# Attention scores and PV products run across attention cores, with the adaLN blocks as hooks between them (8 cores)

## The chip, the cores and the metric

The kernel runs on all 8 cores of one Trainium2 chip. Every core executes the same program on its own share of the tokens, and no core waits for another. The metric is the device time of the slowest core in microseconds (us). Each core has TensorE (PE, matmuls; PEld are its weight loads), VectorE (DVE), ScalarE (ACT), GpSimd (POOL) and SyncE (SP), which issue in order and meet through semaphores, and 16 DMA engines.

## The reference, cut to what matters

Two layers of a diffusion backbone. Layer 0 has windowed grouped-query attention with a sink logit per head, layer 1 a Conformer convolution module; each is followed by a squared-ReLU MLP. Every sub-layer is modulated by adaLN (shift, scale and gate from SiLU(cond) through a linear map with 6 x 1024 outputs per layer). Only the attention and the adaLN maps are touched here:

```python
def context_attention(q, k, v, sink):        # prompt tokens: 32 sequences of 256
    s = jnp.einsum('bqhgd,bshd->bhgqs', qg, k) * ATTN_SCALE
    p = softmax(concat([s, sink]))[..., :-1]
    o = jnp.einsum('bhgqs,bshd->bqhgd', p, v)
def latent_window_attention(q, k, v, k_ctx, v_ctx, sink):   # sample tokens: 2 of 4096
    # a block of 128 queries sees its own block, the one before and the one behind
    # (masked to +-128 tokens) and 256 context keys, in one softmax with the sink
...
def modulation(cond, w, b):
    m = (jax.nn.silu(cond) @ w + b)[..., None, :]
    return jnp.split(m, N_MOD, axis=-1)
```

There are 16 heads of 64 in 4 groups that share a key and value head.

## The kernel before, in words

A core handles 1024 prompt tokens (phase 0, `run_phase(0)`), then 1056 sample tokens (phase 1, `run_phase(1)`). Features lie on the partitions, tokens along the free axis. The program is written once in order; `op()` (line 181) puts every instruction on its engine's list, and works out its waits from the cells of SBUF and the banks of PSUM that it reads and writes. So the order of calls is the order on each engine. Every recorded operation has the line number L59 in the profile, since it is issued through one helper; DMAs have L204.

**Attention.** `attn_core` treats one attention core: one group of 4 heads (j), one block of nqw queries, and a list of key tiles of 128 (`ktiles`). For every tile `scores(ti)` issues four matmuls (64 rows deep, nqw columns) into a pair of PSUM banks from SC_PAIRS, and one ACTIVATE Exp that writes 128 x 4*nqw to one of six buffers PT; a tile with a mask is then multiplied by it on POOL. `pv(ti)` issues one matmul with 4*nqw columns that adds to the bank `po`; the V operand is widened by 64 columns of ones, so that rows 64 to 127 of `po` hold the sums of the softmax. `po` comes from `bank("st")`, which alternates between banks 4 and 5. Up to three tiles' scores are issued, then PV and further scores alternate, all within the attention core.

**Normalisation.** `attn_norm` (line 636) adds the sink on DVE (64x512), takes Ln and Exp with scale -1 on ACT (two ACTIVATEs of 64x512, the reciprocal), and multiplies on DVE in two halves (64x256) into H. It is deferred by one attention core through `attn_pending`: the normalisation of core c-1 is issued after the last PV of core c. `attn_flush` issues what is left.

**Phase 0** has 32 attention cores (4 sequences, 4 groups, 2 query halves) of two tiles each, nqw = 128, no masks. **Phase 1** has 10 blocks of queries times 4 groups, five tiles each, of which the first and the third have masks; the first and the last block have 16 queries, the other eight 128.

**adaLN.** `ada(0, [b])` computes 1024 of the 6144 outputs for both conditionings: 8 groups of 8 matmuls (128x128 weights, 2 columns) into the "mm" banks 0 to 3, each group followed by one DVE TENSOR_SCALAR of 128x2. Blocks 0 and 1 come at the start of the program. Blocks 2 to 5 stand ahead of the four sequences of the phase-0 attention. At its end each block releases its weight slot.

**The weight ring.** Four slots of 1024x1024 bf16. `need` takes the next piece, `release` frees its slot and `prefetch` issues the load of the next piece at once, as two DMAs of 1024 KB each on POOL's queue. Around the change the order is ada0_0, ada0_1, wq, wk, wv, ada0_2 to ada0_5, wo, w1_0_0, w2_0_0, w1_0_1, w2_0_1 and so on.

After the attention come the output projection (`wo`) with layer norm and preparation of H, and then the MLP, whose work items run over four blocks f and the token tiles.

Of the kernel before, what the change touches and what calls it, by code (L numbers as in the profile page):

```python
# [72 lines left out]
class Sched:  # L73
# [107 lines left out]
    def op(self, eng, fn, reads=(), writes=(), inc=True):  # L181
        e = self.eng[eng]
        reads, writes = self._flat(reads), self._flat(writes)
        waits = self._waits(e, self._deps(reads, writes, own=e.stream.idx))
        st = e.stream
        val = st.val + 1
        if inc:
            st.val = val
        e.pending_noinc = not inc
        e.ops.append((waits, _eager(fn), (st.sem, 1) if inc else None))  # L190
        self._record(st, val, reads, writes)
# [66 lines left out]
def build_program():  # L258
# [40 lines left out]
    def vcol(name, i=0):  # L299
        o = VOFF[name] + i  # L300
        return VEC.ap[:, o:o + 1]
# [7 lines left out]
    def bank(pool, width=512):  # L309
        st = bank_rr[pool]  # L310
        b = st[1][st[0] % len(st[1])]
        st[0] += 1
        return S.psum(b, width)
# [25 lines left out]
    def need(name):  # L339
        rs = ring_state  # L340
        i = rs["use"]
        assert rs["order"][i] == name, (rs["order"][i], name)
        while rs["next_load"] <= i:
            assert rs["free"], ("ring full", name)
            ring_issue()
        rs["use"] += 1
        return rs["slot_of"][i][0]

    def release(slot):
        si = [k for k in range(4) if RING[k] is slot][0]  # L350
        assert si not in ring_state["free"]
        ring_state["free"].append(si)
        prefetch()
# [11 lines left out]
    def ada(l, blocks=range(6)):  # L365
        for j in blocks:
            slot = need(f"ada{l}_{j}")
            for m in range(8):
                ps = bank("mm", 2)
                for kc in range(8):  # L370
                    op("pe", lambda h, ps=ps, slot=slot, m=m, kc=kc: h.matmul(
                        ps.ap, slot.ap[:, kc, m * 128:(m + 1) * 128], SILUC.ap[:, kc, :], start=(kc == 0), stop=(kc == 7)),
                        reads=[slot, SILUC], writes=[ps], inc=(kc == 7))
                op("dve", lambda h, ps=ps, l=l, j=j, m=m: h.tensor_scalar(
                    MODS.ap[:, l, j * 8 + m, :], ps.ap, vcol(f"ada_b{l}", j * 8 + m), None, ALU.add),
                    reads=[ps, VEC], writes=[MODS])
            release(slot)
# [197 lines left out]
    attn_pending = []  # L575
# [2 lines left out]
    scp_rr = [0]  # L578
    SC_PAIRS = [(0, 1), (2, 3), (6, 7)]

    def attn_core(B, j, qcol, nqw, ocol, ktiles):
        po = bank("st", 4 * nqw)
        nk = len(ktiles)
        ptvs = []

        def scores(ti):
            kfn, va_ap, va_v, mask = ktiles[ti]
            pi = pt_rr[0] % 6
            pt_rr[0] += 1
            ptv = B["PT"].v(pi, 0, 4 * nqw)  # L590
            ptvs.append(ptv)
            b0, b1 = SC_PAIRS[scp_rr[0] % 3]
            scp_rr[0] += 1
            pss = [S.psum(b0, 2 * nqw), S.psum(b1, 2 * nqw)]
            for half in range(2):
                ps = pss[half]
                k_ap, k_v = kfn(half)
                for gi in range(2):
                    hd = 4 * j + GORD[half * 2 + gi]
                    c = hd // 2  # L600
                    assert hd % 2 == half
                    op("pe", lambda h, ps=ps, gi=gi, c=c, half=half, k_ap=k_ap: h.matmul(
                        ps.ap[:, gi * nqw:(gi + 1) * nqw], k_ap, B["Q"].ap[half * 64:(half + 1) * 64, c, qcol:qcol + nqw],
                        start=True, stop=True),
                        reads=[k_v, B["Q"].v(c, qcol, nqw)], writes=[ps], inc=(gi == 1))
            src = S.ps[:, b0 * 512:(b0 + 2) * 512].rearrange("p (b n) -> p b n", b=2)[:, :, 0:2 * nqw]
            dst = ptv.ap.rearrange("p (b n) -> p b n", b=2)
            op("act", lambda h, src=src, dst=dst: h.activation(dst, src, AF.Exp, scale=SCALE), reads=pss, writes=[ptv])
            if mask is not None:
                mv, mq0 = mask  # L610
                m_ap = MASKS.ap[:, mv, :].rearrange("p (g q) -> p g q", g=4)[:, :, mq0:mq0 + nqw]
                p_ap = ptv.ap.rearrange("p (g q) -> p g q", g=4)
                op("pool", lambda h, p_ap=p_ap, m_ap=m_ap: h.tensor_tensor(p_ap, p_ap, m_ap, ALU.mult),
                   reads=[ptv, MASKS], writes=[ptv])

        def pv(ti):
            kfn, va_ap, va_v, mask = ktiles[ti]
            ptv = ptvs[ti]
            op("pe", lambda h, ptv=ptv, va_ap=va_ap, ti=ti: h.matmul(po.ap, va_ap, ptv.ap, start=(ti == 0), stop=(ti == nk - 1)),
               reads=[va_v, ptv], writes=[po], inc=(ti == nk - 1))  # L620

        for ti in range(min(3, nk)):
            scores(ti)
        for ti in range(nk):
            pv(ti)
            if ti + 3 < nk:
                scores(ti + 3)
        attn_pending.append(lambda: attn_norm(B, j, nqw, ocol, po))
        if len(attn_pending) > 1:
            attn_pending.pop(0)()  # L630

    def attn_flush():
        while attn_pending:
            attn_pending.pop(0)()

    def attn_norm(B, j, nqw, ocol, po):
        rec = B["REC"].cols((rec_rr[0] % 2) * 512, 4 * nqw)
        rec_rr[0] += 1
        eo = VOFF["es"] + 4 * j
        es_b = VEC.ap[64:128, eo:eo + 4].unsqueeze(2).to_broadcast([64, 4, nqw])  # L640
        r3 = rec.ap[64:128, :].rearrange("p (g q) -> p g q", g=4)
        op("dve", lambda h: h.tensor_tensor(r3, po.ap[64:128, :].rearrange("p (g q) -> p g q", g=4), es_b, ALU.add),
           reads=[po, VEC], writes=[rec])
        op("act", lambda h: h.activation(rec.ap[64:128, :], rec.ap[64:128, :], AF.Ln), reads=[rec], writes=[rec])
        op("act", lambda h: h.activation(rec.ap[64:128, :], rec.ap[64:128, :], AF.Exp, scale=-1.0), reads=[rec], writes=[rec])
        for half in range(2):
            sl = slice(half * 2 * nqw, (half + 1) * 2 * nqw)
            op("dve", lambda h, half=half, sl=sl: h.tensor_tensor(
                H.ap[half * 64:(half + 1) * 64, 2 * j:2 * j + 2, ocol:ocol + nqw],
                po.ap[0:64, sl].rearrange("p (g q) -> p g q", g=2),  # L650
                rec.ap[64:128, sl].rearrange("p (g q) -> p g q", g=2), ALU.mult),
                reads=[po, rec], writes=[H.v(2 * j, ocol, nqw), H.v(2 * j + 1, ocol, nqw)])
# [13 lines left out]
    def va_view(B, blk, j):  # L666
        va = B["VA"]
        lo = va.lo + (blk * 4 + j) * 128 * 2
        return va.ap[:, blk, j, :], V("sb", lo, lo + 256, None)
# [94 lines left out]
    def run_phase(ph):  # L764
# [15 lines left out]
        B = attn_bufs(T_, 8 if ph == 0 else 12, ph == 1)  # L780
# [6 lines left out]
        if ph == 0:  # L787
# [18 lines left out]
            dma("sp", kPo, KOUT.ap[0:64, :, :], reads=[KOUT])  # L806
            dma("sp", vPo, VOUT.ap, reads=[VOUT])
            for s in range(4):
                ada(0, [2 + s])
                for j in range(4):  # L810
                    kts = []
                    for kt in range(2):
                        col = s * 256 + kt * 128
                        kfn = (lambda half, col=col, j=j: (B["KT"].ap[half * 64:(half + 1) * 64, j, col:col + 128], B["KT"].v(j, col, 128)))
                        va_ap, va_v = va_view(B, s * 2 + kt, j)
                        kts.append((kfn, va_ap, va_v, None))
                    for qh in range(2):
                        attn_core(B, j, s * 256 + qh * 128, 128, s * 256 + qh * 128, kts)
            coef(0, cond, 0, 0, 1, 2, None, None, None, part="g")
        else:  # L820
            XHT = S.alloc([8, 512], F32, at=XBASE)
# [61 lines left out]
            for (e, qcol, nqw, mq0) in qblocks:  # L883
                for j in range(4):
                    mprev = 2 if e == 2 else 0
                    mnext = 3 if e == 9 else 1
                    kts = [loc_tile(e - 1, j, (mprev, mq0)), loc_tile(e, j, None), loc_tile(e + 1, j, (mnext, mq0))] + ctx_tiles(j)
                    attn_core(B, j, qcol, nqw, qcol, kts)
        attn_flush()
        def fin(sub_next, t):  # L890
            layer_norm(R, t[0], t[1], LN_TMP)
            prep(sub_next, cond, t[0], t[1])
# [194 lines left out]
```

How the kernel before makes its waits and increments, by code:

```python
                def body(h):  # L218
                    for waits, fn, inc in e.ops:
                        for sem, val in waits:
                            h.wait_ge(sem, val)
                        if fn is not None:
                            ins = fn(h)
                            if inc is not None:
                                ins.then_inc(inc[0], inc[1])
```

## Time and profile before

| | us |
|---|---|
| two timed runs | 2459.3 and 2554.2 |
| their median | 2506.8 |
| profiled execution, slowest core | 2465.2 |
| its span from first to last instruction | 2463.7 |
| busy, PE / DVE / ACT / POOL | 1854.7 (75%) / 1082.8 (44%) / 959.2 (39%) / 219.4 (9%) |
| DMA | 146.75 MB moved, mean 60 GB/s |

The span and the profiled time differ by 1.5 us, which lies around the program. Busy shares are averages over stages with different limits. "PEclk" is the TensorE clock granted, as a share of 2.4 GHz. In a timeline a row gives start, duration, engine, line, operation, written and read tensor, shapes and count of a merged run of instructions, and in brackets the idle time ahead of it and what ended that.

### The profile page before, as it was taken

To read this page: it belongs to the slowest core of one execution; us is meant where nothing else is said; L and a number is where in the kernel's file an instruction comes from. 1 tells how busy PE (TensorE), PEld (TensorE's weight loads), DVE (VectorE), ACT (ScalarE), POOL (GpSimd) and SP (SyncE) were. 2 spreads that over 40 slices of the span, in tenths; PEclk is the share of its full clock that TensorE was granted. 3 is DMA by queue.
4 is the path that set the end of the run, shared out by engine and by line. 5 is a ranking of instruction groups with operands and counts; after the bars stand their busy time and mean duration, and the time that the engine had idled before them with its cause. 6 is when DMAs were issued, how large, how long until landed. Compare 5 with 4: busy or idle time off the path is not lost.

```text
span 2463.7 us, 34330 instructions; the slowest of 8 cores (2437.2 to 2463.7 us)
## 1 busy us (share of the span) xinstructions
PE 1854.7 (75%) x10752; PEld 966.8 (39%) x10872; DVE 1082.8 (44%) x2108; ACT 959.2 (39%) x1746; POOL 219.4 (9%) x316
## 2 busy tenths in 40 slices
PE   0574679897799459997497565679985997649994
PEld 0232234443377224443364222346653543214442
DVE  1234554345433554445432222654456234564445
ACT  0356431115244752115402666532244244652225
POOL 1000000000000100000134333000000001000000
PEclk9875789899899679999698555889997999769997
DMA  9687358864040022444404300104423120012401
GB/s 178 110 148 127 44 75 102 118 85 77 15 69 25 24 34 35 69 71 93 115 1 78 60 1 1 35 4 81 84 40 69 25 46 1 1 34 50 88 1 69
DMA packets 41086, 146.75 MB, mean 60 GB/s; under 512 B 3344, under 2 KB 20880, under 8 KB 27408
## 3 DMA queue, kind: packets, MB, share of 16 engines
q0 software_dynamic: 30608, 121.51, 30.8%
q1 hardware_dynamic: 10304, 23.04, 3.0%
q8 instruction: 95, 1.56, 0.3%
q14 instruction: 79, 0.65, 0.1%
HBM read 255.56 MB, written 10.49 MB: 108 GB/s over the span
## 4 chain that ended last, share of the span: by engine, by line
PE 62%; DVE 13%; ACT 8%; issue 6%; DMA 4%; another core or an unknown queue 3%; POOL 3%; DVEq 0%; ACTq 0%; POOLq 0%; SPq 0%
PE psarena L59 62%; DVE arena L59 13%; ACT arena L59 7%; DMA arena<-W 3%; POOL arena L59 3%; DMA arena<-xH 1%; ACT L59 1%; DVEq L221 0%; DMA yP<-arena 0%; ACTq L221 0%; POOL arena L204 0%; DMA arena<-cT 0%; POOLq L221 0%; SPq L204 0%
## 5 line engine op out<-in xcount | busy, mean ns | idle before, releaser
L59 PE MATMUL psarena<-arena 128*128 128x512 bf16 (+5 forms) x10752 | 1854.7, 334 | 586.6 <-ACT arena L59 287.1
L59 PEld LDWEIGHTS psarena<-arena 128*128 128x128 bf16 (+1 forms) x10872 | 966.8, 102 | 1474.0 <-issue 789.1
L59 DVE SCALAR_TENSOR_TENSOR arena<-psarena,arena 128x512 f32<-128x512 f32 (+5 forms) x730 | 488.3, 677 | 654.5 <-PE psarena L59 375.8
L59 ACT ACTIVATE arena<-arena 128x512 bf16<-128x512 f32 (+9 forms) x1062 | 559.3, 557 | 430.2 <-DVE arena L59 190.8
L59 ACT ACTIVATE arena<-psarena,arena 128x512 f32<-128x512 f32 (+1 forms) x328 | 208.0, 638 | 742.4 <-PE psarena L59 556.0
L59 ACT ACTIVATE arena<-psarena 128x512 bf16<-128x512 f32 (+5 forms) x334 | 165.0, 531 | 303.6 <-PE psarena L59 220.4
L59 DVE TENSOR_TENSOR arena<-psarena,arena 64x256 bf16<-64x256 f32 (+5 forms) x304 | 146.9, 484 | 297.1 <-ACT arena L59 203.3
L59 DVE TENSOR_TENSOR arena<-arena 128x512 f32<-128x512 f32 (+3 forms) x440 | 228.9, 554 | 59.4 <-ACT arena L59 37.5
L204 POOL DMA_DIRECT2D arena<-W x118 | 68.0, 585 | 1603.3 <-PE psarena L59 1601.9
L59 DVE TENSOR_SCALAR arena<-arena 128x128 bf16<-128x128 f32 (+4 forms) x422 | 136.0, 359 | 157.8 <-PE psarena L59 100.6
L59 POOL TENSOR_TENSOR arena<-arena 128x512 bf16<-128x512 bf16 (+3 forms) x124 | 116.4, 953 | 225.6 <-ACT arena L59 132.4
L59 DVE TENSOR_SCALAR arena<-psarena,arena 128x2 f32<-128x2 f32 (+2 forms) x144 | 45.6, 335 | 115.3 <-PE psarena L59 106.4
L59 POOL CAST arena<-arena 128x256 bf16<-128x256 f32 x64 | 27.7, 469 | 253.4 <-DVE arena L59 232.0
L59 ACT ACT_TABLE_LOAD x22 | 28.2, 1283 | 19.6 <-DVE arena L59 15.0
L59 DVE TENSOR_SCALAR arena<-psarena 128x512 f32<-128x512 f32 (+2 forms) x26 | 14.8, 569 | 44.3 <-PE psarena L59 44.3
L59 DVE COPY arena<-psarena 64x512 f32<-64x512 f32 (+1 forms) x16 | 8.8, 554 | 35.6 <-ACT arena L59 35.6
L59 DVE MEMSET arena<- 128x8 f32 (+4 forms) x8 | 15.3, 1908 | 5.2 <-issue 3.6
L59 POOL MEMSET arena<- 128x2048 bf16 (+2 forms) x3 | 5.1, 1715 | 24.3 <-ACT arena L59 21.4
L59 DVE COPY arena<-arena 128x8 f32<-128x8 f32 x12 | 4.0, 334 | 1.4 <-DVE arena L59 0.3
L59 DVE SCALAR_TENSOR_TENSOR arena<-arena 128x8 f32<-128x8 f32 x6 | 1.0, 167 | 0.8 <-DVE arena L59 0.3
L204 POOL DMA_DIRECT2D arena<-vctx x1 | 0.9, 894 | 0.1
L204 POOL DMA_DIRECT2D arena<-masks x1 | 0.7, 672 | 0.8 <-POOLq L259 0.8
(5 smaller groups left out, 0.9 us busy)
## 6 DMA issues: line engine op xcount, KB each, us to landing
arena<-W POOLq DMA_DIRECT2D x114, 1024.0 KB, 15.2
arena<-xS SPq DMA_DIRECT2D x3, 1408.0 KB, 9.3
arena<-xP SPq DMA_DIRECT2D x2, 2048.0 KB, 82.3
yP<-arena SPq DMA_DIRECT2D x2, 2048.0 KB, 7.8
yS<-arena SPq DMA_DIRECT2D x2, 2048.0 KB, 7.3
arena<-xH SPq DMA_DIRECT2D x1, 2048.0 KB, 16.4
arena<-rope SPq DMA_DIRECT2D x1, 1536.0 KB, 15.3
arena<-W POOLq DMA_DIRECT2D x4, 256.0 KB, 28.6
```

What stands on the lines that cost most here:

```text
L59: return lambda h: getattr(h, name)(*a, **k)
L204: e.ops.append((waits, lambda h: h.dma_start(out=out, in_=in_), (slot.sem, 16)))
```

## The change

In phase 0 and in phase 1 `attn_core` now only notes its arguments in a list. `attn_run` then goes through all tiles of all noted cores in one sequence: scores of the first three tiles, then for each tile PV and the scores of the tile three further on, whichever core it belongs to. `po` is taken at the first PV of a core, and the normalisation of the core before is issued after the last PV, as it was. A hook can be called ahead of a tile's PV. Blocks 2 to 5 of adaLN are such hooks in phase 0, at tiles 16, 32, 46 and 60 of 64; before, they stood ahead of tiles 0, 16, 32 and 48.

```diff
--- before.py
+++ after.py
@@ -578,17 +578,23 @@
     scp_rr = [0]
     SC_PAIRS = [(0, 1), (2, 3), (6, 7)]
 
+    attn_cores = []
+
     def attn_core(B, j, qcol, nqw, ocol, ktiles):
-        po = bank("st", 4 * nqw)
-        nk = len(ktiles)
-        ptvs = []
-
-        def scores(ti):
+        attn_cores.append((B, j, qcol, nqw, ocol, ktiles))
+
+    def attn_run(hooks=None):
+        items = [(ci, ti) for ci, c in enumerate(attn_cores) for ti in range(len(c[5]))]
+        ptv_of = {}
+        po_of = {}
+
+        def scores(ci, ti):
+            B, j, qcol, nqw, ocol, ktiles = attn_cores[ci]
             kfn, va_ap, va_v, mask = ktiles[ti]
             pi = pt_rr[0] % 6
             pt_rr[0] += 1
             ptv = B["PT"].v(pi, 0, 4 * nqw)
-            ptvs.append(ptv)
+            ptv_of[(ci, ti)] = ptv
             b0, b1 = SC_PAIRS[scp_rr[0] % 3]
             scp_rr[0] += 1
             pss = [S.psum(b0, 2 * nqw), S.psum(b1, 2 * nqw)]
@@ -613,21 +619,32 @@
                 op("pool", lambda h, p_ap=p_ap, m_ap=m_ap: h.tensor_tensor(p_ap, p_ap, m_ap, ALU.mult),
                    reads=[ptv, MASKS], writes=[ptv])
 
-        def pv(ti):
+        def pv(ci, ti):
+            B, j, qcol, nqw, ocol, ktiles = attn_cores[ci]
+            nk = len(ktiles)
+            if ti == 0:
+                po_of[ci] = bank("st", 4 * nqw)
+            po = po_of[ci]
             kfn, va_ap, va_v, mask = ktiles[ti]
-            ptv = ptvs[ti]
+            ptv = ptv_of.pop((ci, ti))
             op("pe", lambda h, ptv=ptv, va_ap=va_ap, ti=ti: h.matmul(po.ap, va_ap, ptv.ap, start=(ti == 0), stop=(ti == nk - 1)),
                reads=[va_v, ptv], writes=[po], inc=(ti == nk - 1))
-
-        for ti in range(min(3, nk)):
-            scores(ti)
-        for ti in range(nk):
-            pv(ti)
-            if ti + 3 < nk:
-                scores(ti + 3)
-        attn_pending.append(lambda: attn_norm(B, j, nqw, ocol, po))
-        if len(attn_pending) > 1:
-            attn_pending.pop(0)()
+            if ti == nk - 1:
+                attn_pending.append(lambda: attn_norm(B, j, nqw, ocol, po))
+                if len(attn_pending) > 1:
+                    attn_pending.pop(0)()
+
+        LOOK = 3
+        for n in range(min(LOOK, len(items))):
+            scores(*items[n])
+        for n, it in enumerate(items):
+            if hooks and n in hooks:
+                hooks[n]()
+            pv(*it)
+            if n + LOOK < len(items):
+                scores(*items[n + LOOK])
+        attn_cores.clear()
+        attn_flush()
 
     def attn_flush():
         while attn_pending:
@@ -806,7 +823,6 @@
             dma("sp", kPo, KOUT.ap[0:64, :, :], reads=[KOUT])
             dma("sp", vPo, VOUT.ap, reads=[VOUT])
             for s in range(4):
-                ada(0, [2 + s])
                 for j in range(4):
                     kts = []
                     for kt in range(2):
@@ -816,6 +832,7 @@
                         kts.append((kfn, va_ap, va_v, None))
                     for qh in range(2):
                         attn_core(B, j, s * 256 + qh * 128, 128, s * 256 + qh * 128, kts)
+            attn_run(hooks={16: lambda: ada(0, [2]), 32: lambda: ada(0, [3]), 46: lambda: ada(0, [4]), 60: lambda: ada(0, [5])})
             coef(0, cond, 0, 0, 1, 2, None, None, None, part="g")
         else:
             XHT = S.alloc([8, 512], F32, at=XBASE)
@@ -886,7 +903,7 @@
                     mnext = 3 if e == 9 else 1
                     kts = [loc_tile(e - 1, j, (mprev, mq0)), loc_tile(e, j, None), loc_tile(e + 1, j, (mnext, mq0))] + ctx_tiles(j)
                     attn_core(B, j, qcol, nqw, qcol, kts)
-        attn_flush()
+        attn_run()
         def fin(sub_next, t):
             layer_norm(R, t[0], t[1], LN_TMP)
             prep(sub_next, cond, t[0], t[1])
```

## Rows read from the trace of the kernel before

**Rows 1.** The page: spans of all cores.
```profile
span 2463.7 us, 34330 instructions; the slowest of 8 cores (2437.2 to 2463.7 us)
```

**Rows 2.** Busy time by stage of core 4: engines, clock, DMA share, GB/s.
```profile
core 4: us, PE busy (x) PEld busy (x) DVE busy (x) ACT busy (x) POOL busy (x), PEclk, DMA share, GB/s
145.70:262.50 116.80, 61.79 (x559) 28.67 (x568) 56.19 (x130) 75.04 (x128) 5.00 (x10) 0.52 0.74 130
262.50:334.00 71.50, 42.82 (x175) 17.72 (x177) 44.33 (x77) 35.59 (x57) 3.69 (x5) 0.78 0.56 74
1338.20:1525.60 187.40, 113.05 (x777) 41.16 (x789) 47.45 (x96) 126.21 (x222) 72.46 (x64) 0.59 0.20 35
```

**Rows 3.** Timeline of phase 0, one cycle of an attention core.
```profile
151.63 1.34 ACT L59 ACTIVATE arena<-arena 64x512 f32<-64x512 f32 x2
...
153.00 1.09 ACT L59 ACTIVATE arena<-psarena 128x512 bf16<-128x512 f32 x2
153.08 1.67 DVE L59 TENSOR_TENSOR arena<-psarena,arena 64x256 bf16<-64x256 f32 x3 [2.22 <-ACT arena L59]
154.14 0.23 PEld L59 LDWEIGHTS psarena<-arena 128*128 128x128 bf16 x2 [1.52 <-issue]
...
154.84 1.34 ACT L59 ACTIVATE arena<-arena 64x512 f32<-64x512 f32 x2 [0.75 <-DVE arena L59]
...
157.38 1.56 PE L59 MATMUL psarena<-arena 128*128 128x512 bf16 x10 [1.65 <-ACT arena L59]
```

**Rows 4.** Waits of PE in phase 0, then in phase 1 (total, times, longest).
```profile
PE psarena L59 <- ACT arena L59: 49.1, 32, 2.0
...
PE psarena L59 <- POOL arena L59: 74.3, 32, 2.7
```

**Rows 5.** Timeline of phase 1: one cycle, and the first and last Ln.
```profile
1348.09 1.34 ACT L59 ACTIVATE arena<-arena 64x512 f32<-64x512 f32 x2
...
1401.78 1.34 ACT L59 ACTIVATE arena<-arena 64x512 f32<-64x512 f32 x2
...
1405.36 0.10 PEld L59 LDWEIGHTS psarena<-arena 128*128 128x128 bf16 x1 [2.38 <-issue]
...
1406.23 0.10 PEld L59 LDWEIGHTS psarena<-arena 128*128 128x128 bf16 x1 [0.20 <-issue]
1406.49 0.60 ACT L59 ACTIVATE arena<-psarena 128x512 bf16<-128x512 f32 x1 [1.68 <-PE psarena L59]
...
1407.31 0.60 ACT L59 ACTIVATE arena<-psarena 128x512 bf16<-128x512 f32 x1 [0.22 <-PE psarena L59]
1407.93 1.35 ACT L59 ACTIVATE arena<-arena 64x512 f32<-64x512 f32 x2
...
1525.61 1.34 ACT L59 ACTIVATE arena<-arena 64x512 f32<-64x512 f32 x2
```

**Rows 6.** Timeline and stage table of phase 1 where the clock rose.
```profile
1411.42 0.10 PEld L59 LDWEIGHTS psarena<-arena 128*128 128x128 bf16 x1 [2.38 <-issue]
...
1412.23 1.19 ACT L59 ACTIVATE arena<-psarena 128x512 bf16<-128x512 f32 x2 [1.36 <-PE psarena L59]
...
1408.50:1412.40 3.90, 1.36 (x22) 0.89 (x22) 1.53 (x3) 2.42 (x6) 2.26 (x2) 0.94 0.00 0
```

**Rows 7.** Timeline of phase 0 around adaLN blocks (evictions; two Ln).
```profile
145.72 2.50 DVE L59 TENSOR_SCALAR arena<-psarena,arena 128x2 f32<-128x2 f32 x8
...
170.87 1.34 ACT L59 ACTIVATE arena<-arena 64x512 f32<-64x512 f32 x2 [0.75 <-DVE arena L59]
...
177.51 1.34 ACT L59 ACTIVATE arena<-arena 64x512 f32<-64x512 f32 x2
```

**Rows 8.** Page part 6: DMA issues, median us to landing.
```profile
arena<-W POOLq DMA_DIRECT2D x114, 1024.0 KB, 15.2
```

**Rows 9.** Timeline of phase 1, small attention cores.
```profile
1532.82 0.60 ACT L59 ACTIVATE arena<-arena 64x64 f32<-64x64 f32 x2
...
1535.45 0.60 ACT L59 ACTIVATE arena<-arena 64x64 f32<-64x64 f32 x2
```

## The prediction

> **What bounds the kernel now.** I began with the cores' spans: they lie within 1.1% of each other [rows 1], so one core stands for all, and I read core 4, the slowest. The table of its stages [rows 2] shows the two attention stages that the diff touches: 116.8 us for the prompt tokens (phase 0) and 187.4 us for the full-size attention cores of the sample tokens (phase 1), with a few small ones ahead of and behind them. The reader is to see that no engine is full there: PE 53% and 60%, ACT 64% and 67%, with PE's clock mostly at its lower level (0.52 and 0.59 of 2.4 GHz, where 0.50 is the level of 1.2). A stage in which no engine is full is bound by a chain of waits, so the timeline has to be read.
>
> Phase 0 repeats one pattern per attention core [rows 3]. I call the two ACTIVATEs of 64x512 "Ln, Exp" (the normalisation), the 128x512 ones "e" (a tile's exponential). ACT runs Ln and Exp (1.34), then two e (1.09), then idles 0.75 for DVE. DVE starts 0.11 after Exp's end, runs the two products of that normalisation and the sum of the next one (1.67), and the next Ln follows 0.09 later. 1.34 + 0.11 + 1.67 + 0.09 = 3.21: the normalisations form a closed loop, and the pitch of the Ln confirms it (151.63 to 154.84, and so on: 3.20 on the mean of the cycles without an adaLN block). The exponentials and PE's wait of 1.65 us all lie inside it. So PE's 49.1 us of waits for ACT in this stage [rows 4] are cover, not cost.
>
> Phase 1 repeats a longer one [rows 5]: Exp ends at 1403.12, then come e0 and POOL's mask on tile 0, PE's first PV weight load is at 1405.36, e3 starts at 1406.49, e4 at 1407.31, and Ln at 1407.93. Here the exponential, the mask, PV and the next scores are in series. From Ln at 1348.09 to Ln at 1525.61 there are 30 such cycles [rows 5]: 177.52 / 30 = 5.92 each. Single ones are 6.06 to 6.15 at the low clock and 5.4 to 5.6 where the clock rose for a while (9 of 30).
>
> **What the change moves.** Scores now run three tiles ahead across the borders of attention cores. But the PV results share two PSUM banks (4 and 5), and attn_norm of core c-1 is still issued only after the last PV of core c. Core c+1 takes the bank of core c-1, so its first PV waits for the two DVE products of norm(c-1). That wait existed before. What is new is what stands between it and the next Ln. In the old order the scores of core c+1 (both in phase 0, three in phase 1) stood ahead of that PV, and the next Ln followed on ACT right after the exponentials of core c+1 itself: none of these waited for the PV in phase 0, only e3 and e4 did in phase 1. In the new order the Ln of norm(c) comes on ACT after the exponentials of tiles up to two ahead of PV(c+1, last). In phase 0 that is e of the second tile of core c+2, whose scores stand behind PV(c+1, first) on PE; in phase 1 it is e3 and e4 of core c+1 and e0 and e1 of core c+2, all with their scores behind that PV. A new loop closes: Exp, products, first PV, next scores, e, Ln.
>
> **Phase 0, the new loop.** From Exp's end to the weight load of the first PV: 152.97 to 154.14 = 1.17 [rows 3]. From that weight load to the e of the scores behind it: phase 1 has exactly this pair, PV and one tile's scores, 1405.36 to 1406.49 = 1.13 [rows 5]. Then e 0.60, a gap of 0.02, Ln and Exp 1.34. Sum 1.17 + 1.13 + 0.60 + 0.02 + 1.34 = 4.26 against 3.20, +1.06. DVE's sum (0.69 after the products) is done at about 1.8 and no longer decides. With 32 cores, 30 such cycles lie before the two last normalisations: +31.8 us. Bounds: +0.74 a cycle if the clock were high (0.81 for the middle term, the weight load at 1411.42 to e at 1412.23 [rows 6]), and 0 if the old loop still bound.
>
> **The adaLN blocks.** Today each costs the stretch that it adds between two Ln: 170.87 to 177.51, 6.64 instead of 3.20, so 3.44 [rows 7]; the next ones 199.94 to 205.68 (2.54) and 228.11 to 234.27 (2.96); the first, ahead of all scores, some 2.4 (its eight evictions take 2.50 [rows 7], the first scores come at their end). Together 11.3. In the new place a block stands directly ahead of a first PV. PE is free there for about 2.5 us of the new cycle, but the eight evictions (2.50 on DVE) stand behind the products, which end 1.04 after Exp: 1.04 + 2.50 = 3.54. The last group's matmuls are done one eviction (0.31) before, so PV starts at about 3.25 and not at 1.17, +2.1 each. Four make 8.4: **-2.9 us**. Bounds: fully covered (-11.3) or as dear as the dearest now, 4 x 3.44 (+2.5). With each block the ring's release and the load behind it (two DMA issues on POOL, which has nothing else in this stage) move later: items 16, 32, 46, 60 instead of 0, 16, 32, 48 of 64. The loads behind are wo, w1_0_0, w2_0_0 and w1_0_1. A weight load's median to landing is 15.2 us [rows 8]. The last is issued about 9 us before this stage ends, and 71.5 us of projection and layer norm [rows 2] pass before the MLP starts, whose first two work items don't use it. I cost the move at nothing; the cover is those 71.5 us.
>
> **Phase 1, the new loop.** 1.17 and 1.13 as above bring e3. Then PE sets the pace: one PV and one tile's scores take 1405.36 to 1406.23 = 0.87 from weight load to weight load [rows 5], 0.85 between the starts of exponentials. ACT gets e3, e4 and the next core's e0 and e1 at that pace before the next Ln: 3 x 0.85 + 0.60. Then 0.02 + 1.34. Sum 1.17 + 1.13 + 2.55 + 0.60 + 0.02 + 1.34 = 6.81 against 5.92. The masks drop out: e2's mask (72.46 us / 64 = 1.13 on POOL [rows 2]) is done 0.10 + 0.60 + 0.10 + 1.13 = 1.93 after Exp, ahead of its PV at 2.9, and e0's is made a whole normalisation ahead. At the high clock ACT is the pace (1.09 for two): 1.17 + 0.81 + 4 x 0.545 + 0.02 + 1.34 = 5.52 [rows 6]. With 31 cycles, no high clock at all is +27.6, today's share of shorter cycles (9 of 30, average 6.42) +15.5. I take half of today's share, average 6.62: **+21.7 us**, because the busy share of PE falls as the same work is spread over a longer cycle, from 0.60 towards 0.53; phase 0 with 0.53 has a clock of 0.52 [rows 2]. The eight small cores (nqw = 16) go the same way: today's pitch is 2.66 [rows 9]; new, some 0.6 to the first PV, 0.59 to e3, three paces of 0.33, 0.22 + 0.02 + 0.60 = 3.02, +2.9 for the eight.
>
> **Sum.** +31.8 - 2.9 + 21.7 + 2.9 = +53.5. Against the profiled execution (2465.2 us, of which the span is 2463.7) that is **2519 us**, a ratio of 1.022. The two timed runs are 2459.3 and 2554.2, so the median shown (2506.8) is 42 above the profiled execution; a median after that has such a run in it would be as much above my figure.
>
> **Rivals.**
> *ACT or PE becomes the bound, faster.* This is what the added overlap would give if the banks of the PV results were free in time. Then phase 1 would take 5 x 0.60 + 1.34 = 4.34 a core, level with PE's 5 x 0.87 = 4.35: -1.57 x 31 = -48.7. In phase 0 the old loop of 3.20 would remain and the adaLN blocks be covered, -11.3. Together -60: 2405. For it speaks PE's 74.3 us of waits for POOL in phase 1 [rows 4], which do vanish. Against it is the issue order of attn_norm. The point from which it decides: norm(c-1), which is issued one tile ahead of PV(c+1, first), would have to take less than the 0.87 of that tile, and it takes 1.34 + 1.17 alone. Chance 0.08.
> *The clock comes back.* In phase 1 PE's work is now one unbroken stretch of 5 x 0.87 = 4.35 us per cycle, where today the wait for e4 breaks it and after such bursts the granted clock did rise at times (0.94 from 1408.5 to 1412.4 [rows 6]). If it stayed high, phase 1 gives (5.92 - 5.52) x 31 = -12, phase 0 +0.74 x 30 = +22, the blocks -3, the small cores +2: +9, 2474. Chance 0.14; I give it no more since each burst still ends in an idle stretch of some 2.4 us.
> The Trainium skill, "TensorE: Matmul & The Clock Gate", section "Why this matters for your kernels", advises keeping TensorE busy without a break to have the full clock. By that advice the unbroken stretch speaks for this second rival and for 2474; today's rows, with shorter bursts at mostly 0.5, neither confirm nor refute it.
> *The change does not do what it says.* The same loops bind, only the stall's name changes: 2465. Chance 0.08.
> *The loads come late.* Releases shifted by 30 to 40 us meet the MLP's own weights; a late load costs up to its time to landing, 15.2 us [rows 8], and two in a row some 30. With the main loop: about 2545. Chance 0.05.
> The forecast has 0.65. About three quarters of its cases lie above the 49 us that make 2% (some 2% is also about what a measurement of this kernel can tell from no change).
>
> The Trainium skill, "Perfetto Trace Analysis", section "Optimization Strategy", says that a gap that repeats evenly on the engine to be filled can mean too few buffers for the next tile. The trace agrees as far as it goes: the gap of 1.65 ahead of PV recurs in nearly every phase-0 cycle [rows 3], and two banks are all that the PV results have.
>
> **Chances.** Slower by over 2%: 0.49 + 0.05 = 0.54. Within 2%: 0.16 + 0.14 + 0.06 = 0.36. Faster by over 2%: 0.08 and a rest of 0.02. The range: down to the returned clock, 2472; up to the low clock throughout with the dear blocks (31.8 + 2.5 + 27.6 + 2.9, 2530), a late load on top, and room for a median that takes in a run like the slower one shown: 2580.
>
> **What would show it.** In phase 0 the Ln pitch goes from 3.20 to 4.26, ACT's idle time has PE and not DVE as its releaser, and PE's first PV waits for DVE. In phase 1 PE's waits for POOL go, waits for DVE (products) of about 2.4 us take their place, once per core, and the pitch is 6.4 to 6.8. The stretches of the adaLN blocks are 2 us each. I am wrong if the first PV of a core doesn't wait for DVE, or if the granted clock of phase 1 rises well above 0.6.

## The result and the profile after

The changed kernel takes 2521.1 us (median of 11 runs) against 2459.9 for the one before (10 runs): a ratio of 1.0244, 95% interval 1.0226 to 1.0263. It is slower, by 61 us. The profiled execution has a span of 2522.2 against 2463.7. Some executions of every kernel, in which the cores of a die show a lower clock, take longer: the medians include them, the ratios here and below leave them out.

The page's first line, to compare with [rows 1]:

```profile
span 2522.2 us, 34479 instructions; the slowest of 8 cores (2496.7 to 2522.2 us)
```

Stages of core 4 (columns as in [rows 2]), the phase-0 attention and the full-size cores of phase 1 from first to 31st Ln:

```profile
149.50:288.00 138.50, 62.85 (x569) 24.67 (x579) 55.16 (x126) 76.28 (x126) 4.83 (x10) 0.52 0.57 104
1367.00:1573.00 206.00, 123.22 (x733) 35.71 (x746) 45.90 (x90) 126.14 (x209) 68.71 (x61) 0.51 0.11 22
```

ACT is busy 55% in phase 0 (64% before) and 61% in phase 1 (67% before): the same work is spread over more time. The granted clock of phase 1 is 0.51, where it was 0.59.

Phase 0, one attention core in the timeline of core 7, the slowest, to compare with [rows 3]:

```profile
153.47 1.34 ACT L59 ACTIVATE arena<-arena 64x512 f32<-64x512 f32 x2
154.84 0.60 ACT L59 ACTIVATE arena<-psarena 128x512 bf16<-128x512 f32 x1
154.91 1.66 DVE L59 TENSOR_TENSOR arena<-psarena,arena 64x256 bf16<-64x256 f32 x3 [2.54 <-ACT arena L59]
155.97 0.10 PEld L59 LDWEIGHTS psarena<-arena 128*128 128x128 bf16 x1 [2.65 <-issue]
...
157.05 0.60 ACT L59 ACTIVATE arena<-psarena 128x512 bf16<-128x512 f32 x1 [1.61 <-PE psarena L59]
...
157.67 1.34 ACT L59 ACTIVATE arena<-arena 64x512 f32<-64x512 f32 x2
```

The two e no longer run as a pair. Ln and Exp end at 154.81, one e follows, and the products start on DVE. PE's weight load of the first PV comes at 155.97, 1.16 after Exp and about 0.1 after the two products (they end 1.04 after Exp; the third operation in that row is the next sum). The second e starts 1.08 later, and only behind it comes Ln. The pitch from Ln to Ln is 4.20 instead of 3.20. Ahead of the second e, ACT waited 1.61 for PE; the idle time of 0.75 for DVE is gone.

PE's waits on core 4, phase 0 and then phase 1, to compare with [rows 4]:

```profile
PE psarena L59 <- DVE arena L59: 70.2, 32, 2.9
...
PE psarena L59 <- DVE arena L59: 82.8, 30, 3.0
```

The 49.1 us for ACT and the 74.3 us for POOL are now 70.2 and 82.8 us for DVE, once per attention core, 2.2 and 2.8 us each. The change did remove the waits that it aimed at. It put a longer one in their place.

Phase 1 on core 7, to compare with [rows 5]:

```profile
1477.60 1.35 ACT L59 ACTIVATE arena<-arena 64x512 f32<-64x512 f32 x2
1478.97 0.60 ACT L59 ACTIVATE arena<-psarena 128x512 bf16<-128x512 f32 x1
...
1480.10 0.10 PEld L59 LDWEIGHTS psarena<-arena 128*128 128x128 bf16 x1 [2.70 <-issue]
...
1480.97 0.11 PEld L59 LDWEIGHTS psarena<-arena 128*128 128x128 bf16 x1 [0.20 <-issue]
1481.23 0.60 ACT L59 ACTIVATE arena<-psarena 128x512 bf16<-128x512 f32 x1 [1.67 <-PE psarena L59]
...
1482.05 0.60 ACT L59 ACTIVATE arena<-psarena 128x512 bf16<-128x512 f32 x1 [0.22 <-PE psarena L59]
...
1482.92 0.60 ACT L59 ACTIVATE arena<-psarena 128x512 bf16<-128x512 f32 x1 [0.28 <-PE psarena L59]
...
1483.85 0.60 ACT L59 ACTIVATE arena<-psarena 128x512 bf16<-128x512 f32 x1 [0.33 <-PE psarena L59]
...
1484.47 1.34 ACT L59 ACTIVATE arena<-arena 64x512 f32<-64x512 f32 x2
```

Exp ends at 1478.95, the first PV's weight load is at 1480.10 (1.15 later), e3 at 1481.23 (1.13), then e4 and the next core's e0 and e1 at PE's pace of 0.82 to 0.93, and Ln 0.62 after the last. The pitch is 6.87. On core 4 the first and the last of 30 cycles:

```profile
1366.97 1.34 ACT L59 ACTIVATE arena<-arena 64x512 f32<-64x512 f32 x2
...
1573.26 1.34 ACT L59 ACTIVATE arena<-arena 64x512 f32<-64x512 f32 x2
```

206.29 / 30 = 6.88 on the mean, against 5.92.

An adaLN block in phase 0 (ACT alone, core 4; compare [rows 7]):

```profile
177.46 1.34 ACT L59 ACTIVATE arena<-arena 64x512 f32<-64x512 f32 x2
...
183.16 0.60 ACT L59 ACTIVATE arena<-psarena 128x512 bf16<-128x512 f32 x1 [3.73 <-PE psarena L59]
183.78 1.34 ACT L59 ACTIVATE arena<-arena 64x512 f32<-64x512 f32 x2
```

The Ln before it and the Ln behind it are 6.32 apart, 2.12 more than 4.20; the other three blocks add 1.55, 2.11 and 1.55.

### The profile page after: what moved, and what is told of

It is laid out like the page before. It is cut to its first block, busy times and chain, and to the rows that moved or that the text cites. A ratio compares the mean times of both kernels' runs of the same rounds, so it can differ in the third digit from the quotient of the medians.

```text
span 2522.2 us, 34479 instructions; the slowest of 8 cores (2496.7 to 2522.2 us)
## 1 busy us (share of the span) xinstructions
PE 1900.0 (75%) x10872; PEld 961.9 (38%) x10872; DVE 1082.8 (43%) x2108; ACT 971.2 (39%) x1746; POOL 220.4 (9%) x316
## 4 chain that ended last, share of the span: by engine, by line
PE 64%; DVE 13%; ACT 8%; issue 6%; DMA 4%; another core or an unknown queue 3%; DVEq 0%; POOL 0%; ACTq 0%; SPq 0%; POOLq 0%
PE psarena L59 64%; DVE arena L59 13%; ACT arena L59 8%; DMA arena<-W 3%; ACT L59 1%; DMA arena<-xH 1%; DVEq L221 0%; DMA yP<-arena 0%; ACTq L221 0%; POOL arena L204 0%; POOL arena L59 0%; DMA arena<-cT 0%; SPq L204 0%; POOLq L221 0%
## 5 line engine op out<-in xcount | busy, mean ns | idle before, releaser
L59 PE MATMUL psarena<-arena 128*128 128x512 bf16 (+5 forms) x10872 | 1900.0, 336 | 600.0 <-DVE arena L59 286.6
L59 ACT ACTIVATE arena<-psarena 128x512 bf16<-128x512 f32 (+5 forms) x334 | 176.5, 531 | 368.1 <-PE psarena L59 281.7
L59 POOL CAST arena<-arena 128x256 bf16<-128x256 f32 x64 | 27.6, 467 | 253.5 <-DVE arena L59 232.1
```

The costliest lines, as they stand in the source:

```text
L59: return lambda h: getattr(h, name)(*a, **k)
```

## The experiments

"Pitch" is the distance between successive Ln of full-size attention cores in the timeline of core 4, as in the cycles above. The value given is that of the cycles without an adaLN block; "mean" says where it is one over first to last Ln. Ratios are to the kernel before, with 95% intervals. Experiments 1, 2, 4, 5, 6, 7, 8, 9 and 12 start from the changed kernel, 3, 10 and 11 from the one before.

| kernel | pitch phase 0 | pitch phase 1 | ratio |
|---|---|---|---|
| before | 3.20 | 6.06, mean 5.92 with the shorter ones | 1 |
| changed | 4.20 | 6.87 | 1.0244 (1.0226 to 1.0263) |
| 1 normalisation not deferred | 3.20 | 6.63 | 1.0084 (1.0051 to 1.0117) |
| 2 three PV banks | 3.20 | 6.00 | 1.0012 (0.9991 to 1.0033) |
| 3 blocks moved alone | 3.20 | 6.06, mean 5.88 | 1.0006 (0.9985 to 1.0026) |
| 4 blocks in old places | 4.20 | 6.87 | 1.0223 (1.0180 to 1.0267) |
| 5 lookahead of two | 4.20 | 8.16 | 1.0404 (1.0372 to 1.0436) |
| 6 phase 0 alone | 4.20 | 6.06, mean 5.89 | 1.0093 (1.0064 to 1.0123) |
| 7 three banks, masks first | 3.20 | 5.07 | 0.9920 (0.9890 to 0.9949) |
| 8 and 12, and the sum split off | 2.48 | 5.07 | 0.9779 (0.9724 to 0.9835) |
| 9 as 8 with two banks | 4.20 | 6.87 | 1.0220 (1.0175 to 1.0266) |
| 10 before, masks first | 3.20 | 6.18 | 1.0012 (0.9984 to 1.0040) |
| 11 before, sum split off | 2.99 | 6.06, mean 5.89 | 0.9978 (0.9950 to 1.0005) |

**1. The normalisation is not deferred.**

```diff
-                if len(attn_pending) > 1:
+                if len(attn_pending) > 0:
```

> The changed kernel, but each normalisation is issued at once after the last PV of its own core instead of one core later. Theory A (the loop closes through the PV bank: the first PV of a core waits for the products of the normalisation issued just ahead of it): that wait disappears, since the normalisation of the core two back was issued a whole core earlier. Phase 0 goes back to a pitch of 3.20 (the DVE/ACT loop of the sum, Ln, Exp, products). Phase 1 is then held by another chain: Ln, Exp, e2, its mask, PV 2 to 4, sum: 1.34 + 0.60 + 0.10 + 1.13 + 0.05 + 0.87 + 0.87 + 0.54 + 0.10 + 0.69 + 0.10 = 6.3. Total about 2467, ratio to before 1.003. Theory B (three tiles of lookahead put too many exponentials ahead of the next Ln on ACT, the bank does not matter): the pitches stay at 4.2 and 6.9 and the ratio at 1.024.

Phase 0 went back to 3.20 and the ratio to 1.0084. Theory B foresaw no change. Phase 1 came to 6.63 where 6.3 was expected (the terms written there add up to 6.39); its chain in the timeline of core 4:

```profile
1400.77 1.34 ACT L59 ACTIVATE arena<-arena 64x512 f32<-64x512 f32 x2 [0.65 <-DVE arena L59]
...
1402.88 1.15 POOL L59 TENSOR_TENSOR arena<-arena 128x512 bf16<-128x512 bf16 x1 [2.39 <-ACT arena L59]
1404.14 0.10 PEld L59 LDWEIGHTS psarena<-arena 128*128 128x128 bf16 x1 [1.89 <-issue]
...
1406.61 0.69 DVE L59 TENSOR_TENSOR arena<-psarena,arena 64x512 f32<-64x512 f32 x1 [3.45 <-PE psarena L59]
...
1407.39 0.63 ACT L59 ACTIVATE arena<-arena 64x512 f32<-64x512 f32 x1 [0.65 <-DVE arena L59]
```

Ln to the mask 2.11, mask and wait 1.26, from that PV to the sum 2.47, sum and wait 0.78: 6.62. The links were the expected ones; the first three were 0.07 to 0.09 longer than I had made them. In phase 1 the trace still names DVE for 24.3 us of PE's waits, 0.8 a core; these waits end with the sum (as at 1407.33), not with the products, and PE's wait for the mask, which is in the chain, comes after them.

**2. A third bank for the PV results.**

```diff
+    bank_rr = {..., "po": [0, [4, 5, 6]], ...}
...
-SC_PAIRS = [(0, 1), (2, 3), (6, 7)]
+SC_PAIRS = [(0, 1), (2, 3)]
...
-            b0, b1 = SC_PAIRS[scp_rr[0] % 3]
+            b0, b1 = SC_PAIRS[scp_rr[0] % 2]
...
-                po_of[ci] = bank("st", 4 * nqw)
+                po_of[ci] = bank("po", 4 * nqw)      # "po": banks 4, 5, 6
```

> The changed kernel with three PSUM banks for the PV results (4, 5, 6) and two pairs instead of three for the scores; normalisations deferred as before. Theory A: the first PV of a core finds its bank free, phase 0 has a pitch of 3.20, phase 1 is held by Ln, Exp, e2, mask, PV and scores, two e: 1.34 + 0.60 + 0.10 + 1.13 + 0.05 + 1.13 + 0.85 + 0.60 + 0.02 = 5.8. Total about 2452, ratio to before 0.997. Theory B: fewer score banks and the same order on ACT, so no better than the changed kernel, ratio 1.024 or more.

Both loops of the change are gone though the order of issue is that of the changed kernel and the scores have one pair of banks less. PE's waits on core 4, phase 0 (two rows) and phase 1 (its longest):

```profile
PE psarena L59 <- ACT arena L59: 44.8, 33, 2.8
PE psarena L59 <- DVE arena L59: 2.5, 4, 0.6
...
PE psarena L59 <- POOL arena L59: 34.9, 45, 0.9
```

The wait for DVE, 70.2 and 82.8 us in the changed kernel, is down to 2.5 us and nothing. The number of PV banks and that of score pairs change together, here and again in experiment 9; two PV banks with two pairs were not tried. That the bank matters and not the pairs rests on these waits and on experiment 1, which takes the loop away with both numbers as they were.

The ratio is 1.0012, expected 0.997. Phase 1 in the timeline of core 4:

```profile
1411.48 1.34 ACT L59 ACTIVATE arena<-arena 64x512 f32<-64x512 f32 x2
...
1412.85 1.08 ACT L59 ACTIVATE arena<-psarena 128x512 bf16<-128x512 f32 x2
...
1413.59 1.15 POOL L59 TENSOR_TENSOR arena<-arena 128x512 bf16<-128x512 bf16 x1 [1.76 <-ACT arena L59]
...
1414.86 0.11 PEld L59 LDWEIGHTS psarena<-arena 128*128 128x128 bf16 x1 [1.13 <-issue]
...
1415.94 0.60 ACT L59 ACTIVATE arena<-psarena 128x512 bf16<-128x512 f32 x1 [1.24 <-PE psarena L59]
...
1416.87 0.60 ACT L59 ACTIVATE arena<-psarena 128x512 bf16<-128x512 f32 x1 [0.33 <-PE psarena L59]
...
1417.49 1.34 ACT L59 ACTIVATE arena<-arena 64x512 f32<-64x512 f32 x2
```

Ln, Exp, e2 (in the pair at 1412.85), its mask at 1413.59, PV at 1414.86, the next core's two e, Ln again: 6.01, where the expectation had 5.82; from Ln to the mask, from the mask to PV and between the two e it was 0.07 to 0.09 longer, from PV to the first e 0.05 shorter. The reader is to see what limits the full overlap even with banks enough: the masked tile whose e stands right behind Ln and Exp.

**3 and 4. The adaLN blocks alone.** Experiment 3 is the kernel before with

```diff
-                ada(0, [2 + s])
+                        blk = {8: 2, 16: 3, 23: 4, 30: 5}.get(s * 8 + j * 2 + qh)
+                        if blk:
+                            ada(0, [blk])
```

> The kernel before, with only the adaLN blocks moved: ahead of attention cores 8, 16, 23 and 30 instead of 0, 8, 16 and 24. Theory A: the move itself costs nothing, four blocks at some 3 us each replace 11.3 in total, and no load comes late: ratio 1.000 within 0.003. Rival C (the later releases of weight slots make loads late, and that is the loss of the change): ratio 1.01 or more, with waits of PE for weight loads in the MLP that follows.

Experiment 4 is the changed kernel with

```diff
+            ada(0, [2])                          # ahead of the first scores
...
-            attn_run(hooks={16: lambda: ada(0, [2]), 32: lambda: ada(0, [3]), 46: lambda: ada(0, [4]), 60: lambda: ada(0, [5])})
+            attn_run(hooks={16: lambda: ada(0, [3]), 32: lambda: ada(0, [4]), 48: lambda: ada(0, [5])})
```

> The changed kernel with the adaLN blocks in their old places (ahead of tiles 0, 16, 32 and 48). Theory A: the blocks in the middle cost 1.5 to 2.1 each as in the changed kernel, the first costs 2.4 instead of about 2: the ratio to before stays at 1.024 to 1.026. Rival C: the ratio falls towards 1.01, since the weight slots come free earlier.

1.0006 (against 1) and 1.0223 (against 1.0244), each within its interval: the move of the blocks and of the loads behind them does nothing that can be measured, in the old sequence or in the new. PE's waits for weight loads between 300 and 700 us are 0 to 12.6 us on cores 0, 2, 4 and 6 before, 0 to 8.7 in the changed kernel, and 3.3 to 11.6 in experiment 3. They differ more between cores than between kernels. Rival C falls.

**5. A lookahead of two.**

```diff
-        LOOK = 3
+        LOOK = 2
```

> The changed kernel with a lookahead of two tiles instead of three. Theory A: the loop through the PV bank does not depend on the depth in phase 0, the pitch stays 4.20. In phase 1 the scores of e2 now stand behind the waiting first PV, and e2's mask comes into the loop: 1.17 + 1.13 + 0.60 + 0.10 + 1.13 + 0.10 + 1.13 + 0.87 + 0.60 + 0.02 + 1.34 = 8.2. Ratio to before about 1.04. Theory B (the depth itself is the harm): shallower is better, pitches and ratio fall towards those of before.

4.20, 8.16 and 1.0404 were measured, against 4.20, 8.2 and about 1.04. A shallower lookahead leaves phase 0 as it was and makes phase 1 longer, so the depth is not the harm. PE's waits in phase 1, core 4:

```profile
PE psarena L59 <- DVE arena L59: 68.8, 29, 2.4
PE psarena L59 <- POOL arena L59: 37.6, 29, 1.3
```

The wait for DVE (the bank) stays; a second one for POOL (the mask of e2, whose scores now stand behind the waiting PV) comes on top.

**6. One sequence in phase 0 alone.**

```diff
-    def attn_run(hooks=None):
+    def attn_run(hooks=None, flush=True):
...
-        attn_flush()
+        if flush:
+            attn_flush()
...
                     attn_core(B, j, qcol, nqw, qcol, kts)
-        attn_run()
+                    attn_run(flush=False)
+        attn_flush()
```

> The changed kernel with the tiles in one sequence in phase 0 alone; in phase 1 every attention core is run by itself, as before. Theory A: phase 0 at 4.20, phase 1 at 5.8 to 5.9 again; of the 61 us of the change some 30 remain, ratio 1.012. Theory D (the granted clock, lower over the whole run, is the loss): phase 1 would keep most of its longer pitch.

1.0093, where 1.012 was expected: phase 0 costs some 23 us, phase 1 the remaining 38 or so, with an uncertainty of some 8 on each that the intervals leave. Phase 1, back in the old order, has its clock back:

```profile
1347.00:1528.00 181.00, 115.71 (x777) 40.01 (x776) 47.42 (x93) 122.98 (x219) 68.39 (x62) 0.59 0.13 22
```

so the lower clock in the changed phase 1 comes from its own sequence and not from something that holds over the whole run. Theory D falls.

**7. Three banks, and the masked tiles first.** On top of the edits of experiment 2:

```diff
-kts = [loc_tile(e - 1, ...), loc_tile(e, ...), loc_tile(e + 1, ...)] + ctx_tiles(j)
+kts = [loc_tile(e - 1, ...), loc_tile(e + 1, ...), loc_tile(e, ...)] + ctx_tiles(j)
```

> Three PV banks as in the second experiment, and in phase 1 both masked tiles come first in each attention core. Theory A: what held phase 1 at 6.0 there was e2 with its mask right behind Ln and Exp; now e0 and e1 carry the masks, ahead of them. The masks of e0 and e1 end about 1.5 after the start of Ln, PV 1 at 1.6, PV 2 at 2.5, the next core's e0 at 3.6, e1 to 5.05: pitch 5.1. Phase 0 stays at 3.20. Total about 2437, ratio to before 0.990. Rival: PE's pace of 0.87 a tile or another chain holds it at 6, ratio 1.00.

5.07 against 5.1, and 0.9920 against 0.990. A stage row of phase 1 (core 4) and PE's wait in it:

```profile
1360.00:1440.00 80.00, 70.28 (x395) 18.94 (x395) 24.37 (x48) 64.54 (x110) 34.73 (x31) 0.50 0.00 1
...
PE psarena L59 <- POOL arena L59: 16.7, 34, 0.6
```

PE is busy 70.28 of 80 us, 88%, and waits 0.5 us a core for the mask. The overlap that the change was made for is here. It is worth 0.8%, and the interval excludes 1.

**8 and 12. The sum goes ahead of the products of the core before.** On top of experiment 7, shortened:

```diff
+        rest = attn_norm(B, j, nqw, ocol, po)    # issues the sum on DVE only
+        if attn_pending:
+            attn_pending.pop(0)()                # Ln, Exp, products of core c-1
+        attn_pending.append(rest)
```

> As the one before, and the sum of a normalisation is issued on DVE right after the core's last PV, ahead of the products of the core before; Ln and Exp stay deferred. Theory A: this opens the loop of sum, Ln, Exp and products that holds phase 0 at 3.20; ACT alone remains, 1.34 + 1.09 = 2.44 a core. Phase 1 as in the one before, 5.1. Total about 2417, ratio 0.983. Rival: the loop of DVE and ACT does not bind, phase 0 stays at 3.20 and the ratio at that of the one before.

> The eighth experiment's kernel again, for an interval of its ratio: phase 0 at 2.48 and phase 1 at 5.07 gave a profiled span of 2409, so 0.978 to 0.980 is expected.

0.9779 (0.9724 to 0.9835), 2.2% faster than the kernel before and about 4.5% faster than the changed one (0.9779 / 1.0244 = 0.955). The interval is from the twelfth experiment, where only two times go into the ratio, 2410.7 and 2406.9 us; the eighth gave 2410.8 and 2406.9. Whether the gain is above 2% is left open. Phase 0, core 4:

```profile
181.05 1.34 ACT L59 ACTIVATE arena<-arena 64x512 f32<-64x512 f32 x2
...
182.42 1.08 ACT L59 ACTIVATE arena<-psarena 128x512 bf16<-128x512 f32 x2
182.49 1.74 DVE L59 TENSOR_TENSOR arena<-psarena,arena 64x256 bf16<-64x256 f32 x3 [0.74 <-ACT arena L59]
...
183.53 1.34 ACT L59 ACTIVATE arena<-arena 64x512 f32<-64x512 f32 x2
```

2.48 from Ln to Ln, of which ACT works 1.34 + 1.08 = 2.42: ACT is the bound of these cycles at last. DVE's sum and products (1.74) run beside it. The adaLN blocks are not covered here: each of the four cycles that holds one is 6.31 long, 3.83 more than 2.48. The changed kernel's were 6.32 and 5.75 long, so that the blocks looked cheap there (2.12 and 1.55) because the cycle around them was long.

**9. The same with two PV banks.** Banks and pairs as in the changed kernel, the two other edits kept.

> The kernel of the eighth experiment with the PV results back in two banks (4, 5) and the scores back in three pairs: the masked tiles first and the split sum stay. Theory A: the first PV waits for the products of the normalisation just ahead of it again, and that alone closes the loop of 1.17 + 1.13 + 0.60 + 0.02 + 1.34: phase 0 at 4.20 and phase 1 at 6.87 as in the changed kernel, ratio 1.024. Rival: the order of the masks and the split sum gave the gain, ratio below 1.00.

4.20, 6.87 and 1.0220, as in the changed kernel. PE's waits, phase 0 and phase 1:

```profile
PE psarena L59 <- DVE arena L59: 65.4, 29, 2.7
...
PE psarena L59 <- DVE arena L59: 75.5, 30, 2.8
```

This is the cleanest of the runs: with everything else kept, one PV bank more and one pair of score banks less decide between 1.022 and 0.978.

**10 and 11. The two other edits in the old sequence.**

> The kernel before with both masked tiles first in phase 1. Theory A: in the old sequence the order is of no use, since nothing runs ahead of Ln; PV 1 now waits for the second mask, which ends 1.13 after the first, 0.26 later than PE's pace of 0.87: pitch 6.06 + 0.26 = 6.3, ratio 1.003. Rival: the order is a gain by itself, ratio below 0.995.

6.18 and 1.0012, against 6.3 and 1.003: no gain. The order of the masks is worth something only where tiles run ahead across cores.

> The kernel before with the sum of a normalisation issued on DVE right after the last PV. Theory A: the loop of sum, Ln, Exp, products opens; the next one goes over two cores: products and first PV 1.17 after Exp, two PV and two scores 1.56 + 0.15, two e 1.09, Ln and Exp 1.36, so 5.33 for two, 2.67 a core instead of 3.20. Phase 1 stays. 30 x -0.53 = -16, ratio 0.9935. Rival: no change, 1.000.

The pitch fell to 2.99 and not to 2.67, and the ratio to 0.9978, whose interval holds 1. The loop is another than I had written:

```profile
180.26 0.23 PEld L59 LDWEIGHTS psarena<-arena 128*128 128x128 bf16 x2 [1.61 <-issue]
...
181.48 1.66 DVE L59 TENSOR_TENSOR arena<-psarena,arena 64x512 f32<-64x512 f32 x3 [1.33 <-PE psarena L59]
181.76 1.08 ACT L59 ACTIVATE arena<-psarena 128x512 bf16<-128x512 f32 x2 [0.27 <-PE psarena L59]
182.88 1.34 ACT L59 ACTIVATE arena<-arena 64x512 f32<-64x512 f32 x2
183.26 0.23 PEld L59 LDWEIGHTS psarena<-arena 128*128 128x128 bf16 x2 [1.68 <-issue]
```

PV at 180.26, the sum waits for it and starts at 181.48 (1.22), the sum and the products of the core before take 1.66, and the next PV follows at 183.26: 3.00. With the sum ahead, the products wait for this core's PV, and the next core's PV waits for the products: the bank again, over PE and DVE instead of ACT. I had left DVE's sum out of that loop.

## Why the prediction was right

2519 was forecast, 2521.1 measured; 1.022 and 1.0244.

*The loop through the bank* is shown, not only argued: experiments 1, 2 and 9 take it away or put it back by two different means, and 5 shows that its pitch in phase 0 does not hang on the depth. The signs that the prediction had named came too: PE's first PV waits for DVE once a core (2.8 us each in phase 1, about 2.4 forecast), ACT's waits in phase 0 are for PE, and the clock of phase 1 did not rise.

*The total is closer than its parts.* The forecast was +53.5 on top of the profiled execution of 2465.2 us. Measured from median to median it is +61.2, so 7.7 more; but the profiled execution lay 5.3 above the median of 2459.9, which gave most of that back. That 2519 came within 2.4 of 2521.1 is in this part luck.

*The new loop of phase 0.* Its links: 1.16 for 1.17, 1.08 for 1.13, 0.60, 0.02 and 1.34 as taken. 4.20 for 4.26. On core 4, from the store of kP (issued at 142.87 before and 146.49 after) to the last Ln (260.11 and 287.80), the stage went from 117.24 to 141.31, +24.1 where I had 31.8 - 2.9 = 28.9. The blocks: 7.3 in all after (2.12 + 1.55 + 2.11 + 1.55) against 11.3 before, so -4.0 for my -2.9. The rest, +28.1, is 28 cycles of 1.00 and not 30 of 1.06: the first cycle (3.88) and the two last (3.2) don't have the loop in full.

*The new loop of phase 1.* 6.81 was worked out for the low clock, 6.87 measured. The step that was mis-sized is the share of the high clock: I took half of the 9 in 30 of before and a mean of 6.62, +21.7 over 31 cycles. There is next to none (0.51), and the mean is 6.88, +28.8 over the first 30 cycles and +29.5 over all 31. That is 1.9 above even the bound that I had given, +27.6. My reason, less work in a longer cycle, is not borne out: in experiment 7 PE's busy share is 88% and the clock 0.50; see the last section.

*The small cores:* 3.10 measured on core 7 (Ln at 1356.18 and 1359.28) for 3.02. The 2.66 of before is 2.63 in [rows 9]; nothing hangs on it.

*The sum.* The two misses partly cancel: 28.9 - 24.1 = 4.8 too much in phase 0, 29.5 - 21.7 = 7.8 too little in phase 1. On core 4, 3.6 us more lie ahead of the attention, 24.1 in phase 0, 29.5 from the first to the last full-size Ln of phase 1 and 2.4 behind it; 8.8 came back between the two stages. That is the +50.8 of this core's span; the mean over the eight cores is +58.6. Of the 8.8, 3.9 are shorter waits for weight loads, which differ as much from core to core; the rest of it and the 3.6 ahead of the attention are not explained. So the sum came out right partly by luck, the mechanism did not.

*The rivals.* ACT as the bound was kept out by the bank and by nothing else in phase 0: with a third bank the old loop of 3.20 stood there, as that rival said, and phase 1 first came to 6.00, not 4.35, since the mask took over, which I had not seen. The fastest kernel reached this rival's 2405 or nearly (2406.9 and 2410.8), but by other terms: phase 0 at 2.48, the blocks uncovered, phase 1 at 5.07.

*The returned clock* did not come. This rival also rested on a wrong reading: it said that the wait for e4 breaks PE's stretch in the kernel before. PE's timeline, of the kernel before, the changed one and that of experiment 7 (core 4 each), shows no such break:

```profile
1405.39 3.83 PE L59 MATMUL psarena<-arena 128*128 128x512 bf16 x25 [2.15 <-POOL arena L59]
...
1404.14 4.41 PE L59 MATMUL psarena<-arena 128*128 128x512 bf16 x25 [2.46 <-DVE arena L59]
...
1404.95 4.54 PE L59 MATMUL psarena<-arena 128*128 128x512 bf16 x25 [0.53 <-POOL arena L59]
```

The 25 matmuls of an attention core already ran in one piece, 3.83 us long; e4 makes ACT wait, not PE. The change made the piece 4.41 us long, at 0.51. The advice of the Trainium skill, "TensorE: Matmul & The Clock Gate", section "Why this matters for your kernels", to keep TensorE busy without a break did not bring the full clock in these runs: in experiment 7 pieces of 4.54 us with 0.53 between them, 88% busy, went at 0.50. A stretch with no break at all was not among them.

*The other two.* Late loads fall with experiments 3 and 4. That the same loops bind as before falls with PE's waits, which are now for DVE, and with the two pitches. The gap of 1.65 that the prediction took as a hint of too few banks is a wait for ACT by the trace [rows 3]; a third bank in the old sequence was not tried.

## What to carry to other kernels

When work is to run ahead across the borders of units, list the buffers that pass from one unit to the next, and for each the instruction that frees it. If that instruction is issued just ahead of the one that needs the buffer, everything issued behind the wait moves to its far side, on an in-order engine. Work out the loop that this closes before making the change: for phase 0 it needed five durations and one count of banks. And when an overlap does not pay, give it one buffer more before undoing it: the same sequence was 2.4% slower with two banks, level with the kernel before with three (1.0012), and with two small reorderings on top 2.2% faster.

## What was not expected of the hardware

The granted clock was lower where PE was busier. In the kernel before, PE is busy 113.05 of 187.4 us (60%) and the clock of the full-size cores of phase 1 is 0.59 [rows 2]; with three banks and the masks first, 88% busy, it is 0.50 throughout (the row of experiment 7). The runs fall into two groups, by the order of issue: the five kernels that run phase 1 core by core (before, 3, 6, 10, 11) have 0.59 to 0.61 there, the eight that run it as one sequence (changed, 1, 2, 4, 5, 7, 8, 9) have 0.50 to 0.52, whether their pitch is 5.07 or 8.16. The scores differ in how they lie: core by core, those of three tiles follow each other in a row, 12 short matmuls, and in one sequence each tile's four stand between PVs. Whether that is the cause was not tried. At the low level PE's own 5 x 0.87 = 4.35 is most of the 5.07 of the fastest kernel.
